# A triangular-inverse recurrence: full-width transposes, half-size products in the last level, and paired exponentials

## What was changed

Three things change. The transposes between levels use the full 128 partitions: two transposes of 128x128 into one contiguous stretch of one PSUM bank, which ScalarE then copies to SBUF in one contiguous piece. In the last level each left and right product is made only for the 32x32 quadrant that is used (the same count of matmuls, with 32 rows, 32 weight columns and 32 moving columns), ScalarE copies the left product with two copies of 32 partitions by 128 elements in place of one of 128 by 256, and VectorE reads a contiguous stretch. The two exponentials of a direction are issued back to back in one step, and some feature steps are moved one step earlier.

```diff
--- before.py
+++ after.py
@@ -721,17 +721,17 @@
             {0: [("recip", 0, 0)], 1: [("recip", 0, 1)], 3: [("recip", 0, 2)], 4: [("recip", 0, 3)], 5: [("lora", 0, 0)],
              6: [("recip", 0, 4), ("lora", 1, 0)], 7: [("recip", 0, 5)], 9: [("kk", 0, 0)], 10: [("run", 0, 0)],
              12: [("run", 0, 1)], 13: [("lora", 0, 1), ("run", 0, 2)], 14: [("lora", 1, 1), ("run", 1, 0)]},
-            {0: [("run", 1, 1)], 2: [("rate_k", 0, 0), ("run", 1, 2)], 4: [("key", 0, 0)],
-             5: [("rate_k", 1, 0), ("rate", 0, 0)], 8: [("exp", 0, 0)], 11: [("exp", 0, 1)]},
-            {0: [("kr", 0, 0)], 1: [("kr", 0, 1), ("kr", 0, 2)], 2: [("exp", 1, 0)], 3: [("key", 1, 0)], 4: [("rate", 1, 0)], 5: [("exp", 1, 1)],
+            {0: [("run", 1, 1)], 1: [("rate_k", 0, 0)], 2: [("rate_k", 1, 0), ("run", 1, 2)], 3: [("key", 0, 0)],
+             4: [("rate", 0, 0)], 7: [("exp", 0, 0)]},
+            {0: [("kr", 0, 0)], 1: [("kr", 0, 1), ("kr", 0, 2)], 2: [("exp", 1, 0)], 3: [("key", 1, 0)], 4: [("rate", 1, 0)],
              6: [("kr", 1, 0)], 7: [("kr", 1, 1), ("kr", 1, 2)], 8: [("k_sum", 0, 0)], 9: [("bk", 0, 0)], 10: [("bk", 0, 1)],
              12: [("bk", 1, 0)], 13: [("bk", 1, 1)], 14: [("bonus", 0, 0)]})
         NORM_AHEAD = {12: "square", 14: "norm", 15: "root"}
         EARLY = [("square", 0, 0), ("norm", 0, 0), ("root", 0, 0), ("lora", 0, 0), ("lora", 1, 0), ("lora", 0, 1), ("lora", 1, 1)]
         EARLY += [("recip", 0, i) for i in range(RECIPS)] + [("rate_k", 0, 0), ("rate_k", 1, 0), ("kk", 0, 0)]
-        EARLY += [("run", d, i) for d in range(2) for i in range(3)] + [("exp", 0, 0), ("exp", 0, 1)]
+        EARLY += [("run", d, i) for d in range(2) for i in range(3)] + [("exp", 0, 0)]
         EARLY += [(what, d, 0) for d in range(2) for what in ("key", "rate")] + [("k_sum", 0, 0)]
-        LATE = [("kr", 0, 0), ("kr", 0, 1), ("kr", 0, 2), ("bk", 0, 0), ("bk", 0, 1), ("exp", 1, 0), ("exp", 1, 1), ("kr", 1, 0), ("kr", 1, 1),
+        LATE = [("kr", 0, 0), ("kr", 0, 1), ("kr", 0, 2), ("bk", 0, 0), ("bk", 0, 1), ("exp", 1, 0), ("kr", 1, 0), ("kr", 1, 1),
                 ("kr", 1, 2), ("bk", 1, 0), ("bk", 1, 1), ("bonus", 0, 0)]
 
         AHEAD = {13: "turn", 14: "bonus"}
@@ -1526,7 +1526,7 @@
                     else:
 
                         pe.wait_ge(sem(f"z_ready{d}"), LEVELS * t + level + 2)
-                        turn_halves(t, d)
+                        turn_inverse(t, d, ps[:, 2 * d + 1, 2 * P:4 * P])
 
             def turn_inverse(t, d, dest):
 
@@ -1534,34 +1534,37 @@
                     ins = pe.transpose(dest[:, q * P:(q + 1) * P], flat(xt[t % 2][d][:, q, :, :]), ident)
                 ins.then_inc(sem(f"x_turned{d}"), one(f"x_turned{d}"))
 
-            def turn_halves(t, d):
-
-                for q in range(SIZE // 2):
-                    for h in range(2):
-                        unit = ccol("ident2", 0, C)[half(h), :]
-                        ins = pe.transpose(ps[:, 2 * d + h, P + q * C:P + (q + 1) * C], flat(xt[t % 2][d][half(h), q, :, :]),
-                                           unit)
-                ins.then_inc(sem(f"x_turned{d}"), one(f"x_turned{d}"))
-
             def left_product(t, d, level):
 
+                first, second = blocks(d)
                 for q in range(SIZE // 2):
                     for pos in range(2):
                         for h in range(2):
                             left, right = couple[d][:, 0, h, 2 * q + pos, :], x_sb[d][:, q, h, :]
-                            ins = pe.matmul(ps[half(h), 2 * d + pos, q * C:(q + 1) * C], left[half(pos), :], right[half(pos), :],
-                                            start=True, stop=True)
+                            if level < LEVEL_STEPS - 1:
+                                ins = pe.matmul(ps[half(h), 2 * d + pos, q * C:(q + 1) * C], left[half(pos), :], right[half(pos), :],
+                                                start=True, stop=True)
+                            else:
+                                rows = shifted(C * pos, first)
+                                ins = pe.matmul(ps[shifted(C * h, second), 2 * d + pos, q * C // 2:(q + 1) * C // 2],
+                                                left[rows, second], right[rows, first], start=True, stop=True)
                 ins.then_inc(sem(f"lx{d}"), one(f"lx{d}"))
 
             def right_product(t, d, level):
 
+                first, second = blocks(d)
                 for q in range(SIZE // 2):
                     for pos in range(2):
                         i = 2 * q + pos
                         for h in range(2):
                             left, right = lx_sb[d][:, pos, q, :], xt[t % 2][d][:, q, pos, :]
-                            ins = pe.matmul(ps[half(h), 2 * d, 2 * P + i * C:2 * P + (i + 1) * C], left[half(h), :],
-                                            right[half(h), :], start=True, stop=True)
+                            if level < LEVEL_STEPS - 1:
+                                ins = pe.matmul(ps[half(h), 2 * d, 2 * P + i * C:2 * P + (i + 1) * C], left[half(h), :],
+                                                right[half(h), :], start=True, stop=True)
+                            else:
+                                rows = shifted(C * h, second)
+                                ins = pe.matmul(ps[shifted(C * h, first), 2 * d, 2 * P + i * C // 2:2 * P + (i + 1) * C // 2],
+                                                left[rows, 0:C // 2], right[rows, second], start=True, stop=True)
                 ins.then_inc(sem(f"z{d}"), one(f"z{d}"))
 
             def scan(t, s, part):
@@ -2002,7 +2005,7 @@
                     ins.then_inc(sem(f"v_ready{d}"), one(f"v_ready{d}"))
                 elif k == 1:
                     bank, _ = MISC[("small", t, d)]
-                    x_copy(d, ps[:, bank, 2 * P:4 * P].rearrange("p (q h c) -> p q h c", h=2, c=C))
+                    x_copy(d, ps[:, bank, 2 * P:4 * P])
                     act.wait_ge(sem(f"values{d}"), t + 1)
                     act.copy(bv[par][:, d, :, :, :].rearrange("p a b c -> p a (b c)"), both_banks(d)[:, :, 0:P]).then_inc(
                         sem(f"bv_ready{d}"), one(f"bv_ready{d}"))
@@ -2010,18 +2013,26 @@
                     level, part = divmod(k - 2, 3)
                     if part == 0:
                         act.wait_ge(sem(f"lx{d}"), LEVEL_STEPS * t + level + 1)
-                        act.copy(lx_sb[d].rearrange("p a b c -> p a (b c)"), both_banks(d)[:, :, 0:P]).then_inc(sem(f"lx_ready{d}"), one(f"lx_ready{d}"))
+                        if level < LEVEL_STEPS - 1:
+                            ins = act.copy(lx_sb[d].rearrange("p a b c -> p a (b c)"), both_banks(d)[:, :, 0:P])
+                        else:
+                            _, second = blocks(d)
+                            for h in range(2):
+                                rows = shifted(C * h, second)
+                                ins = act.copy(lx_sb[d][rows, :, :, 0:C // 2],
+                                               both_banks(d)[rows, :, 0:C].rearrange("p a (b c) -> p a b c", b=2))
+                        ins.then_inc(sem(f"lx_ready{d}"), one(f"lx_ready{d}"))
                     elif part == 1:
                         if level == 0:
                             bank, _ = MISC[("turned", t, d)]
                             act.wait_ge(sem(f"turned{d}"), t + 1)
                             act.copy(flat(bkn[par][d]), ps[:, bank, :]).then_inc(sem(f"bkn_ready{d}"), one(f"bkn_ready{d}"))
                     else:
-                        x_copy(d, both_banks(d)[:, :, P:2 * P].rearrange("p h (q c) -> p q h c", c=C))
+                        x_copy(d, ps[:, 2 * d + 1, 2 * P:4 * P])
 
             def x_copy(d, src):
                 act.wait_ge(sem(f"x_turned{d}"), more(f"x_turned{d}"))
-                act.copy(x_sb[d], src).then_inc(sem(f"x_ready{d}"), one(f"x_ready{d}"))
+                act.copy(x_sb[d].rearrange("p a b c -> p (a b c)"), src).then_inc(sem(f"x_ready{d}"), one(f"x_ready{d}"))
 
             def scan(t, s, part):
                 p, g = divmod(t, GROUPS)
@@ -2058,13 +2069,11 @@
                     act.activation(flat(f_k[d]), flat(f_b[d]), ACT.Identity, bias=omka[:, p:p + 1], scale=vcol("ka", p)).then_inc(
                         sem("rate_k"), one("rate_k"))
                 elif what == "exp":
-                    if i == 0:
-                        act.wait_ge(sem("running"), 6 * p + 3 * d + 3)
-                        if 2 * p + d > 0:
-                            act.wait_ge(sem("decayed"), 2 * p + d)
-                        act.activation(f_inc, f_inv[d], ACT.Exp, scale=-E_HALF).then_inc(sem("exponents"), one("exponents"))
-                    else:
-                        act.activation(f_inv[d], f_inv[d], ACT.Exp, scale=E_HALF).then_inc(sem("exponents"), one("exponents"))
+                    act.wait_ge(sem("running"), 6 * p + 3 * d + 3)
+                    if 2 * p + d > 0:
```

(5 more changed lines are left out.)

## What the kernel has to compute

```python
# per chunk and head, all float32
# X = inverse(I - A), A strictly triangular, 64 x 64, built by doubling the block size:
X = I + A * level_mask[0]                       # blocks of 2
for level in range(1, 6):                       # blocks of 4, 8, 16, 32, 64
    Z = (X_old @ A) @ X_old                     # "left product", then "right product"
    X = where(level_mask[level], Z, X)          # only the off-diagonal blocks change
# then, chunk after chunk:  u = X @ (value_term + K @ state);  state = (state + B @ u) * decay
```

## The kernel as it stood

| what | value |
|---|---|
| median of 3 runs | 4793.85 us (4789.64 to 4794.82) |
| profiled execution, own time / span | 4793.85 us / 4792.1 us |
| PE, DVE, ACT busy over the whole span | 96%, 56%, 22% |
| recurrence, PE transposes of it (L1534) | from 1442 us to 2102 us of the span |
| in 1547 to 2117 us: PE, PEld, DVE, ACT busy of 570 us | 527.6, 410.2, 406.5, 355.1 us |
| in 1547 to 2117 us: mean granted PE clock | 0.98 |
| in 1600 to 2100 us: ACT copies after the transposes (L2024, 128x256) | x172, mean 372 ns |
| in 1600 to 2100 us: ACT copies after the left product (L2013, 128x256) | x172, mean 372 ns |
| in 1600 to 2100 us: ACT copies of 64x128 (L2032) | x138, mean 259 ns |
| in 1600 to 2100 us: ACT exponentials 128x768 (L2065, L2067) | x10 each, mean 843 and 847 ns |
| in 1600 to 2100 us: ACT table load ahead of L2065 | x5, mean 1283 ns |
| in 1600 to 2100 us: ACT waited for transposes L1542, L1534 | 61.4, 45.0 us |
| in 1600 to 2100 us: PE waited for ACT copies L2024, for DVE copies L2872 (at L1542) | 11.8, 7.0 us |

### Profiler output for the unedited kernel

The page is one execution under the profiler, slowest core; times in us unless marked ns, Lnnn a source line. Parts: engine busy times, 40 slices in busy tenths (PEclk is TensorE's granted clock), DMA queues, the critical chain, the costliest instruction groups (busy, mean ns, idle before and its releaser), DMA issues.

```text
span 4792.1 us, 70973 instructions
## 1 busy us (share of the span) xinstructions
PE 4581.1 (96%) x30298; PEld 3253.4 (68%) x30298; DVE 2699.2 (56%) x4820; ACT 1036.8 (22%) x2289; POOL 81.2 (2%) x81
## 2 busy tenths in 40 slices
PE   8999999998999999999999999989999999989998
PEld 5556555555537777765886788545887788545886
DVE  3172445544326777754565666674656666674666
ACT  1052100002016666642001110151001110151000
POOL 0000000000000000000000000020000000020000
PEclk9998999998999999998999999989999999989999
DMA  5211122221100000012222122211222222211221
GB/s 236 108 45 53 53 106 106 106 88 53 66 18 3 3 3 3 3 38 104 85 87 89 71 88 79 88 53 71 88 88 80 73 86 80 91 51 70 88 88 44
DMA packets 27049, 339.14 MB, mean 71 GB/s; under 512 B 3024, under 2 KB 3024, under 8 KB 6896
## 3 DMA queue, kind: packets, MB, share of 16 engines
q1 hardware_dynamic: 24048, 324.51, 18.0%
q0 software_dynamic: 2688, 10.09, 0.6%
HBM read 330.40 MB, written 4.19 MB: 70 GB/s over the span
## 4 chain that ended last, share of the span: by engine, by line
PE 88%; DVE 7%; ACT 4%; issue 2%; DMA 0%; SPq 0%; ACTq 0%; DVEq 0%
PE ps L1363 46%; PE ps L1081 23%; PE ps L1563 2%; PE ps L1153 2%; PE ps L1552 1%; PE ps L1493 1%; PE ps L1607 1%; PE ps L1123 1%; ACT arena L1800 1%; PE ps L1304 1%; PE ps L1615 1%; PE ps L1431 1%; PE ps L1542 1%; PE ps L1483 1%; DVE arena L2284 1%
## 5 line engine op out<-in xcount | busy, mean ns | idle before, releaser
L1363 PE MATMUL ps<-arena 128*128 128x256 f32 (+1 forms) x9096 | 2112.5, 394 | 15.1 <-DVE arena L2620 15.1
L1363 PEld LDWEIGHTS ps<-arena 128*128 128x128 f32 x9096 | 1731.9, 191 | 383.4 <-DVE arena L2620 17.5
L1081 PE MATMUL ps<-arena 128*128 128x512 f32 (+3 forms) x3104 | 1151.2, 532 | 10.9 <-ACT arena L1751 7.5
L1081 PEld LDWEIGHTS ps<-arena 128*128 128x128 f32 x3104 | 582.9, 192 | 566.8 <-issue 397.9
L2611 DVE TENSOR_TENSOR arena<-ps,arena 128x512 f32<-128x512 f32 (+1 forms) x250 | 157.6, 630 | 315.4 <-PE ps L1363 313.6
L2611 DVE TENSOR_TENSOR square<-ps,square 128x512 f32<-128x512 f32 (+1 forms) x145 | 99.1, 684 | 176.5 <-PE ps L1363 176.4
L2552 DVE TENSOR_TENSOR arena<-arena 128x1024 f32<-128x1024 f32 (+2 forms) x153 | 190.5, 1245 | 8.7 <-ACT arena L1751 5.5
L1941 ACT COPY square<-ps 128x512 f32<-128x512 f32 (+1 forms) x65 | 37.2, 573 | 659.3 <-PE ps L1363 592.2
L1563 PE MATMUL ps<-arena 64*64 64x64 f32 x3840 | 162.8, 226 | 2.2 <-ACT arena L2013 1.5
L1563 PEld LDWEIGHTS ps<-arena 64*64 64x64 f32 x3840 | 134.8, 138 | 40.9 <-issue 27.0
L1941 ACT COPY arena<-ps 128x384 f32<-128x384 f32 (+1 forms) x35 | 18.5, 530 | 575.1 <-PE ps L1363 549.2
(11 more groups left out here) (338 smaller groups left out, 4814.2 us busy)
## 6 DMA issues: line engine op xcount, KB each, us to landing
arena<-in_panels SPq DMA_DIRECT2D x144, 2048.0 KB, 7.8
arena<-in_panels SPq DMA_DIRECT2D x9, 1536.0 KB, 6.4
arena<-in_bias POOLq DMA_DIRECT2D x8, 512.0 KB, 4.5
arena<-in_x_in SPq DMA_DIRECT2D x1, 3072.0 KB, 10.7
x_save<-arena POOLq DMA_DIRECT2D x1, 2048.0 KB, 7.5
arena<-x_save POOLq DMA_DIRECT2D x1, 2048.0 KB, 13.1
out_x<-arena SPq DMA_DIRECT2D x8, 256.0 KB, 2.2
arena<-in_panels SPq DMA_DIRECT2D x1, 1792.0 KB, 11.6
```

The costliest lines, as they stand in the source:

```text
L1081: ins = pe.matmul(dest, left(k), right(k), start=(k == 0), stop=(k == nk - 1))
L1363: ins = pe.matmul(bank[:, j * cut.side:(j + 1) * cut.side], left[:, k, j * P:(j + 1) * P], right[k], start=(k == 0), stop=(k == cut.rows - 1))
```

## A guess before measuring

The prediction took TensorE's stream in the recurrence, busy 527.6 of 570 us, as the bound. Terms +19 - 15 + 2 + 5 = +11 us were shaded to +8 us, giving 4802 us, range 4780 to 4821 us.

## Timing with the edit

Slower: a run takes 0.67% more time than it did.

| kernel | time, median | difference | ratio, 95% interval |
|---|---|---|---|
| before | 4793.4 us | | |
| changed | 4826.4 us | +33.0 us | 1.0067 [1.0054, 1.008] |

The account below looks back on a forecast made before the run.

Parts of the forecast that it names:

- the likeliest of the three: Whole kernel: slower by over 0.2% had chance 0.40, within 0.2% 0.33, faster by over 0.2% 0.27.
- the price of the exponentials, +5 us: ScalarE's paired exponentials: 0.84 us more ahead of a transpose copy with 0.20 us slack; 0.3 to 0.6 us lands 14 times.
- The wide transposes, +19 us: Transposes between levels on TensorE: full-height pairs hold the stream about 0.10 us longer, 192 times.
- The prediction allowed 3 us for this: Sum of terms: shaded from +11 to +8 us, as part of the transposes fills waits.
- The narrow products, -15 us: Last level on TensorE: right product gains an estimated 0.31 us, 48 times; left product gains little.
- The two narrow copies of ScalarE: Last level: about 0.5 us in place of 0.37 us, 48 times, partly hidden, +2 us.

## Looking back

### Why the prediction was wrong

The prediction said 4802 us, +8 us, with 4780 to 4821 us as the range. Measured were 4826.4 us. The direction was the likeliest of the three; the size was off by a factor of four. Putting one entry of ScalarE's schedule back takes 27 of the 33 us away again; two other terms were mis-sized as well, and nearly made up for each other.

**Main cause.** The first exponential of direction 0, with the table load it needs (1.28 us), moved from step 8 to step 7. A group of chunks has 16 steps: each level is a left product and its copy, then a right product and its masked copy by VectorE, then (but for the last level) a transpose and its copy. ScalarE copies in the first and the third, and from the second level on has no copy in the second. In step 8 the load and the exponential are issued behind the left product's copy, and ahead of a step in which ScalarE owes nothing. In step 7 they are issued behind a transpose's copy and ahead of the left product's copy, which TensorE waits for at once. The readout's own table load, in step 6, isn't part of it: the first pair of heads has no readout beside it, and TensorE waits 2.68 us there too. That single move, in the kernel before and with nothing else changed, took it from 4793.2 to 4815.1 us. Moving it back, with the rest of the change kept, took the changed kernel from 4826.4 to 4799.1 us. The cost has two parts, a longer wait of TensorE and more time at half clock; both are sized below.

**The step that failed: the price of the exponentials, +5 us.** The prediction priced only what pairing adds to one piece of ScalarE work, 0.84 us against a slack of 0.20 us ahead of a transpose copy. It read that slack behind the exponential in its old step and carried it to the new one; the move itself it priced at nothing. What it left out is that the whole chain of 2.87 us (a table load of 1.28 us and exponentials of 0.84 and 0.83 us, which overlap a little) changes the copy it stands ahead of. There TensorE waited 2.68 us where it had waited 0.22 us, once for each of the seven pairs of heads whose exponentials are made here, and the waits for this copy sum to 19.2 us where they had been 1.5 us.

The pairing by itself came out near the +5 us, and that is luck. Paired in the old steps, the exponentials made 4799.0 us, +5.6 us, but the delay of copies that the prediction had priced hardly appears: TensorE's waits in the recurrence sum to 46.9 us in place of 46.4 us. What grew in the profiled execution is the time at half clock, from 41 to 61 us.

**A term that was missing: the clock.** Behind the new wait TensorE's granted clock was 0.50, that is 1.2 GHz, through some 4.5 us of work; before it was 0.50 for some 3.4 us behind a wait of 1.54 us and one of 0.22 us. The time at 0.50 in the recurrence went from 41 to 82 us. The Trainium skill, "TensorE: Matmul & The Clock Gate", Part 1, says that TensorE runs at 1.2 GHz after idleness and at 2.4 GHz after sustained work; the rows agree in that the clock fell in or behind a wait and came back under work. With one exponential in the new step the later wait was 1.58 to 1.95 us, some 0.7 to 1.1 us shorter than the 2.68 us of the changed kernel, and yet the kernel (4815.1 us) was only 2 us faster than with the whole new schedule (4817.0 us), with the mean granted clock of the place at 0.70 in four of six pairs of heads, where the whole schedule had 0.71 in three and 0.79 in three. The stretches of one pair of heads tell the two parts apart. With the one exponential, the stretch took 15.46 us where its mean clock was 0.89 and 16.8 us where it was 0.70; in the kernel before it took 13.7 us at 0.88. So there the wait cost about 1.7 us and the clock 1.3 us more. With the whole new schedule alone, the recurrence on TensorE grew by 26.2 us and TensorE's waits in it by 14.8 us; its stream had the same instructions, so the other 11 us are put down to the clock, by difference.

**The wide transposes, +19 us: right mechanism, landed at half.** Two full-height transposes hold TensorE's stream 0.37 us and four half-height ones 0.26 us, as two halves of the array work at once. The Trainium skill, "TensorEngine Tiling (Array Packing)", Key Properties, says that different tiles can do weight loads and matmuls in parallel; the trace agrees. Alone they made 4801.9 us, +8.6 us. 0.10 to 0.11 us x 192 is 19 to 21 us, and TensorE's waits fell by 9 us, from 46 to 37 us. The prediction allowed 3 us for this.

**The narrow products, -15 us: right direction, sized at twice what the stream gives.** The prediction took 0.65 us for a full right product and expected the narrow one to fall to 0.34 us, 48 times. The narrow one holds the stream 0.37 us. But the 0.65 us stands in an earlier level, where a transpose follows; in the last level the full one holds 0.61 us ahead of the scan in direction 0 and 0.52 us ahead of the next group's raw products in direction 1. And the piece of the scan between the two left products held the stream 0.11 us behind the full product and holds it 0.28 us behind the narrow one, which takes back about what the left products save. From the first left product of the last level to the next group, one group went from 4.14 to 3.76 us; over 22 groups the mean saving is 0.32 us, which for all 24 makes about 8 us, an estimate. Alone the narrow products made 4787.5 us, -5.9 us, with an interval from -2 to -11 us. The two narrow copies of ScalarE cost 0.53 us for 0.37 us, as predicted.

**The sum.** Wide transposes +8.6, narrow products -5.9 and the schedule +23.6 us give +26 us, against +33 us measured. The intervals of the four differences are each several us wide, so a part of these 7 us may be no interaction at all; this was not settled. The other moved steps (rates and keys one step earlier) are not the main cause: they are kept in the changed kernel with the pair put back in step 8, which is 5.9 us above the one before.

### What to carry to other kernels

A long piece in an in-order queue isn't priced by its length but by what stands behind it. List, step by step, which results the bottleneck engine will wait for from that engine, and put table loads and long activations right behind the last of them, ahead of a step in which it owes none. Take the slack from the place to which the work moves, not from where it stands. And a wait of a microsecond or two on TensorE is to be priced with the half-clock work behind it. Read the cost of a short instruction group where it stands in the program, up to the start of what follows it there: the same product held TensorE 0.65, 0.61 or 0.52 us, by what came next.

### What the runs showed of the hardware that I had not expected

- In the kernel before, the granted clock of TensorE fell to 0.50 behind waits as short as 1.54 and 0.22 us, with 0.74 us of work between them. It did so in five of the six readouts with exponentials beside them; in the other one it stayed at 1.00, and the stretch from the variance product to the gate product took 13.09 us in place of 13.7 us. So a fall costs about 0.6 us here.
- A table load of ScalarE took 1.28 us, and the activation behind it started 1.29 us after the load's start (1845.42 and 1846.71 us). The Trainium skill, "ScalarE: Activation LUTs", What ACT_TABLE_LOAD costs, gives 1283 ns for the load, which agrees, and a drain of about 1380 ns beside it, which these rows don't show: the operation ahead of the load ended at 1845.40 us.
- Float32 products of 32x32x32 on 32-row tiles held the stream short, 16 records in 0.26 us where they are spread over four positions, and in 0.37 us where over two. The next 64x64 products started 0.52 us behind the start of a full right product and 0.37 us behind that of a narrow one with a quarter of the weights and half of the columns, so it gave back far less than its size suggests.
